# A two-layer gated trunk on eight cores: six weight slots, double gate products, three-deep sample states and a reordered start

**Profiler page.** The page is one execution under the profiler, slowest core; times in us unless marked ns, Lnnn a source line. Parts: engine busy times, 40 slices in busy tenths (PEclk is TensorE's granted clock), DMA queues, the critical chain, the costliest instruction groups (busy, mean ns, idle before and its releaser), DMA issues.

```text
span 2482.4 us, 39180 instructions; the slowest of 8 cores (2461.5 to 2482.4 us)
## 1 busy us (share of the span) xinstructions
PE 2373.5 (96%) x13466; PEld 1173.7 (47%) x13466; DVE 1254.5 (51%) x2084; ACT 842.3 (34%) x1598; POOL 213.3 (9%) x234
## 2 busy tenths in 40 slices
PE   6899889999999999999999988999999999999998
PEld 3444444545445444444454444445454454444444
DVE  3566675334357333443655656643433654333446
ACT  4565564222223111111345655531222331111133
POOL 1032320000000000000011232100000000000000
PEclk9999999999999999999999999999999999999999
DMA  9533926227174040413361366251623722222102
GB/s 189 107 98 103 173 64 150 98 71 150 68 161 78 1 68 1 68 18 60 92 138 43 107 136 132 98 133 69 124 63 115 149 43 35 34 35 34 18 35 111
DMA packets 140394, 215.42 MB, mean 87 GB/s; under 512 B 11403, under 2 KB 121483, under 8 KB 134026
## 3 DMA queue, kind: packets, MB, share of 16 engines
q0 software_dynamic: 82112, 78.46, 22.5%
q1 hardware_dynamic: 58090, 134.45, 15.7%
HBM read 237.80 MB, written 54.00 MB: 118 GB/s over the span
## 4 chain that ended last, share of the span: by engine, by line
PE 84%; DVE 6%; DMA 4%; issue 3%; ACT 3%; SPq 0%; DVEq 0%; POOL 0%; ACTq 0%; POOLq 0%
PE ps L553 41%; PE ps L567 27%; PE ps L818 9%; PE ps L561 3%; DMA Sf<-sgla 2%; DVE pt L1222 2%; PE ps L593 1%; DVE tmp L1238 1%; DMA vec_t<-vecs 1%; PE ps L838 1%; DVE Sf L1413 1%; DMA xt<-xp 1%; DMA gla_s<-Sf 1%; DVE U L1363 0%; ACT lv L958 0%
## 5 line engine op out<-in xcount | busy, mean ns | idle before, releaser
L553 PE MATMUL ps<-hnP,wring 128*128 128x512 bf16 x5120 | 1174.1, 381 | 9.7 <-DVE Sf L1413 3.1
L553 PEld LDWEIGHTS ps<-hnP,wring 128*128 128x128 bf16 x5120 | 500.3, 98 | 592.7 <-issue 23.7
L567 PE MATMUL ps<-wring,a 128*128 128x512 bf16 x2048 | 448.9, 379 | 0.0
L1169 ACT ACTIVATE rl<-ps 128x512 f32<-128x512 f32 x272 | 162.4, 597 | 648.3 <-PE ps L553 547.8
L1556 DVE TENSOR_TENSOR a<-rl 128x512 bf16<-128x512 f32 x256 | 177.2, 692 | 280.0 <-ACT rl L1169 280.0
L567 PEld LDWEIGHTS ps<-wring,a 128*128 128x128 bf16 x2048 | 199.7, 98 | 237.4
L1574 DVE TENSOR_TENSOR h<-h,ps 128x512 f32<-128x512 f32 x272 | 186.7, 687 | 224.8 <-PE ps L567 224.8
L1154 ACT ACTIVATE sg<-ps 128x512 f32<-128x512 f32 x192 | 114.7, 597 | 406.1 <-PE ps L553 406.1
L567 PE MATMUL ps<-wring,hnP 128*128 128x512 bf16 x768 | 188.3, 395 | 15.8 <-DVE U L1363 9.5
L1525 DVE TENSOR_TENSOR tmp<-sg,ps 128x512 f32<-128x512 f32 x136 | 93.5, 687 | 167.2 <-PE ps L818 154.4
L1523 DVE TENSOR_TENSOR acc<-sg,ps 128x512 f32<-128x512 f32 x68 | 46.7, 687 | 174.6 <-PE ps L818 160.9
(11 more groups left out here) (214 smaller groups left out, 2056.7 us busy)
## 6 DMA issues: line engine op xcount, KB each, us to landing
wring<-w_ff POOLq DMA_DIRECT2D x32, 1024.0 KB, 11.7
wring<-w_in POOLq DMA_DIRECT2D x30, 1024.0 KB, 14.2
Sf<-sgla SPq DMA_DIRECT2D x64, 256.0 KB, 3.1
gla_s<-Sf SPq DMA_DIRECT2D x64, 256.0 KB, 2.4
H4s<-H_d SPq DMA_DIRECT2D x16, 1024.0 KB, 4.9
OBs<-OB_d SPq DMA_DIRECT2D x16, 1024.0 KB, 7.6
h_d<-h SPq DMA_DIRECT2D x17, 512.0 KB, 2.6
h<-h_d SPq DMA_DIRECT2D x17, 512.0 KB, 9.2
```

The costliest lines, as they stand in the source:

```text
L553: i = mm(o[:, 0:n], w[:, kt, c0:c0 + 128], hn(b)[:, kt, :], start=kt == 0, stop=kt == KT - 1)
L567: i = mm(o, rows_[:, kt, :], w[:, kt, :], start=kt == 0, stop=kt == kts - 1)
L1169: A(out=rl[n % 4][:, :], in_=bank(st), func=AF.Relu).then_inc(*free(st))
```

**Starting point.**

- time, median of 3 runs: 2482.86 us (2482.18 to 2491.21)
- profiled execution: its own time: 2483.43 us
- its span on the slowest core (core 1): 2482.4 us; the eight cores 2461.5 to 2482.4 us
- TensorE busy: 2373.5 us, 96% of the span
- VectorE, ScalarE, GpSimd busy: 1254.5, 842.3, 213.3 us
- TensorE busy in 0 to 75 us: 50.17 us, granted clock 0.95
- in 75 to 110 us: 27.94 of 35 us, 0.98
- in 202 to 425 us: 200.47 of 223 us, 0.96
- in 1345 to 1641 us: 263.56 of 296 us, 0.96
- in 720 to 1290 us: 569.93 of 570 us, 1.00
- GpSimd idle ahead of the casts `Sinb`, ended by a load of `Sf`: 206.4 us, 36 times

**Computes.**

```
q, k, v, g_out, g_lr, xp, u, vv, gates = split(n @ w_in)
# A: gated linear attention, 4 heads, chunk by chunk
g_log = log_sigmoid(g_lr @ w_gk2 + b_gk) / 16
o, state = gla_mix(q, k, v, g_log, state)
a = (rms_norm(o) * silu(g_out)) @ w_br_a
# B: causal pooling over windows 2, 4, 8, 16;  C: spatial gate in chunks of 128
b = pool_mix(xp) @ w_br_b
c = spatial_gate(gelu(u), gelu(vv)) @ w_br_c
h = h + (sum of sigmoid(gate_i) * branch_i) @ w_out
h = h + relu(rms_norm(h) @ w_ff1)**2 @ w_ff2
```

**Change tried.** The ring has six weight slots in place of seven, which makes room for a second pair of gate products `tmp4` and a third cast `Sinb`. With two pairs, step `B` of tile t waits for GpSimd's product of tile t-2 rather than t-1; the wait for `N` of tile t-1 stays. GpSimd casts sample states two steps ahead instead of one. At the start, the first product of `vS` and the first two of `v` stand between the turnings of tiles 1 to 4, and the weight chunks after the first are asked for when row tile 1 has landed, no longer row tile 3. In the later input norms, each turning comes one slot of the weave later.

```diff
-NSLOT = 7
+NSLOT = 6
@@ def input_norms(slots)
         for i in range(1, 4):
-            slots.put(n + 4 + i, ("T", "i", 0, t + i - 1), ("hx", "i", 0, t + i))
-        slots.put(n + 8, ("T", "i", 0, t + 3))
+            if i > 1:
+                slots.put(n + 4 + i, ("T", "i", 0, t + i - 2))
+            slots.put(n + 4 + i, ("hx", "i", 0, t + i))
+        slots.put(n + 8, ("T", "i", 0, t + 2))
+        slots.put(n + 9, ("T", "i", 0, t + 3))
@@ def timetable()
+    early = [("vS", 0, 0)] + [("v", 0, 0, 0, j) for j in range(3)]
     for t in range(5):
         out += [("norm", "i", 0, t + 2)] if t < 3 else []
         out += [("hx", "i", 0, t + 1)] if t < 4 else []
         out += [("T", "i", 0, t)]
+        if t == 0:
+            out.append(("layer", 0))
+        if 1 <= t < 4:
+            out.append(early[t - 1])
     for l in range(DEPTH):
-        out.append(("layer", l))
-        first = gla_main(l, 0)
+        if l:
+            out.append(("layer", l))
+        first = [st for st in gla_main(l, 0) if st not in early[:3]]
         if l == 0:
             slots = Slots()
             input_norms(slots)
-            first = weave(first, slots) + slots.pop(GLA_SLOTS)
+            first = weave(first, slots)
+            for n in sorted(slots):
+                first += slots[n]
@@ def build(counted)
-    tmp4 = [sba("tmp4_%d" % i, [128, 4, 128], F32, 69 + 2 * i) for i in range(2)]
+    tmp4 = [[sba("tmp4_%d%d" % (p, i), [128, 4, 128], F32, (69, 101)[p] + 2 * i) for i in range(2)] for p in range(2)]
-    Sinb = [sba("Sinb%d" % i, [128, 2, 256], BF16, 96 + i) for i in range(2)]
+    Sinb = [sba("Sinb%d" % i, [128, 2, 256], BF16, (96, 97, 105)[i]) for i in range(3)]
@@ VectorE, step B
+                if t >= 2:
+                    dve.wait_ge(*at("H4m", l, t - 2, h2))
                 if t:
-                    dve.wait_ge(*at("H4m", l, t - 1, h2))
                     dve.wait_ge(*full(("N", l, t - 1, h2)))
@@ GpSimd, start
-        pool.wait_ge(*at("x3", 3))
+        pool.wait_ge(*at("x1", 1))
         for c in range(1, NSLOT):
             load(c)
@@ GpSimd, step sp3 (hp 0)
-                G.tensor_copy(out=Sinb[0][:, :, :], in_=Sf[0][:, :, :]).then_inc(*sig("Sinb", l, 0))
+                for u in range(2):
+                    pool.wait_ge(*at("Sfld%d" % u, l, u))
+                    G.tensor_copy(out=Sinb[u][:, :, :], in_=Sf[u][:, :, :]).then_inc(*sig("Sinb", l, u))
@@ GpSimd, step smp
-                n = u + 1
+                n = u + 2
                 if n < 2 * NSEQ_S:
-                    if n >= 2:
-                        pool.wait_ge(*full(("kvS", l, n - 2)))
+                    if n >= 3:
+                        pool.wait_ge(*full(("kvS", l, n - 3)))
                     pool.wait_ge(*at("Sfld%d" % (n % NSF), l, n))
-                    G.tensor_copy(out=Sinb[n % 2][:, :, :], in_=Sf[n % NSF][:, :, :]).then_inc(*sig("Sinb", l, n))
+                    G.tensor_copy(out=Sinb[n % 3][:, :, :], in_=Sf[n % NSF][:, :, :]).then_inc(*sig("Sinb", l, n))
```

More of the change, by code:

```diff
@@ L393, in build @@
     END = nc.sbuf_usable_end // 32 * 32
-    assert W + 101 * KB <= END, (W + 101 * KB, END)
+    assert W + 109 * KB <= END, (W + 109 * KB, END)
     def sba(name, shape, dt, kb):
@@ L721, in pe_program @@
                         c = (2 * q + hf) * 128 + i * LS
-                        z = mm(o[:, c:c + LS], Sinb[u % 2][:, q, hf * 128:(hf + 1) * 128], kqS[:, 0, h, i * LS:(i + 1) * LS],
+                        z = mm(o[:, c:c + LS], Sinb[u % 3][:, q, hf * 128:(hf + 1) * 128], kqS[:, 0, h, i * LS:(i + 1) * LS],
                                start=False, stop=i == NSEQ_S - 1, skip_group_check=True)
@@ L1376, in dve_program @@
                     dve.wait_ge(*at("hst6", 0))
-                gated(("o", l, t, h2), l, t, h2, go[b % 2][:, 4 * h2:4 * h2 + 4, t % 4 * 128:(t % 4 + 1) * 128], tmp4[h2][:, :, :], sqg[h2])
+                gated(("o", l, t, h2), l, t, h2, go[b % 2][:, 4 * h2:4 * h2 + 4, t % 4 * 128:(t % 4 + 1) * 128], tmp4[t % 2][h2][:, :, :], sqg[h2])
             elif kind == "sp1":
@@ L1649, in pool_program @@
                 pool.wait_ge(*at("rsg", l, t, h2))
-                headnorm(gv, tmp4[h2][:, :, :], rsg[h2]).then_inc(*sig("H4m", l, t, h2))
+                headnorm(gv, tmp4[t % 2][h2][:, :, :], rsg[h2]).then_inc(*sig("H4m", l, t, h2))
             elif kind == "sP":
```

**Forecast.** TensorE was taken as the bound, busy 2373.5 of 2482.4 us, so only its idle time could be won. The terms 5 + 6 + 5 + 2 + 2 - 4 gave 16 us won, 2467 us, range 2446 to 2484 us.

**Outcome.** Run time stayed within half a per cent, down by 0.41%.

The changed kernel takes 2471.08 us in the median of 10 runs (lowest 2468.55), the kernel before 2484.07 us beside it; some runs of both, which these medians hold, were disturbed and are left out of the ratio, which is 0.9959 with a 95% interval of 0.9944 to 0.9974. By that ratio the change wins 10 us, or 0.41%, which is clear of noise. A second series on another chip gave 2467.89 against 2477.77 us, ratio 0.9969 (0.9956 to 0.9983).

What follows compares the result with a forecast made beforehand.

Steps and rivals of the forecast that it cites:

- Later turnings: Turnings after the start come one heavy product later: 6 us won of about 13 us of waits for rows.
- Early products between the first turnings: First 25 us: three products fill TensorE's gaps ahead of turnings, with chunk 0 there in time; 5 us won.
- Earlier requests for the chunks: At the start, asking earlier for chunks after the first makes them compete with row tiles; counted within 5 us won.
- Third cast: TensorE's 15.7 us wait for sample casts: a third won, 5 us, since late state loads stay.
- Doubled gate product: VectorE freed from GpSimd's product of the tile before: 2 us off the 7.2 us attT wait; U's 9.5 us stays.
- Fewer slots: Six weight slots load the last projection chunks later, second output chunk tightest: 4 us lost over both layers.
- Half clock: Shorter TensorE gaps spare some products at half clock (3.6 instead of 1.9 us): 2 us won.

**Why the prediction was right in its direction and range, and wrong in parts.**

The prediction was 2467 us, 16 us won, with a range of 2446 to 2484 us. Measured were 2471.08 us, 10 us won, ratio 0.9959 (0.9944 to 0.9974). The direction and the range held, and the largest term of the sum, the later turnings, was the true one. The chance was set highest on faster by over 0.5%, and the measured 0.41% lies just under that. A second series on another chip gave 0.9969. That the sum missed by no more than 6 us is in part luck: gains that were not there were partly made up for by one gain that was set too small and by a charge that was hardly due.

**The main cause.** The kernel is faster because the later input turnings no longer wait for their rows. In the kernel before, VectorE evicted one turning before it made the next row, and TensorE turned each row right after, so that turning, eviction and next row formed a ring of 2.85 us per tile around a heavy product of 1.7 us. One slot of delay in the weave, the order in which turnings stand among the heavy products, lets VectorE make the next row while TensorE turns the last one: 2.18 us per tile. With this part of the change alone the kernel had a ratio of 0.9975 (0.9964 to 0.9985) and the mean span of the cores fell by 8.8 us, of the 10.0 us that the whole change gave on the same chip (ratio 0.9969). With this part undone and all else kept, it took 1.002 (1.001 to 1.003) of the time before.

**Later turnings, 6 us forecast: right, a little small.** The waits for rows after the first 36 us fell from 13.1 to 7.3 us a core with that part alone, and the first block, up to the first product of the second prompt block, from 108.2 to 100.2 us. Most of the rest is put down to the clock: TensorE stood 4.0 instead of 7.7 us a core at the lower of its two levels in that block, and 3.7 us less at half the clock are worth at most 1.9 us.

**Early products between the first turnings, 5 us forecast: this is the step that failed.** The prediction took the idle time ahead of the first turnings as time to be filled, with chunk 0 there in time, and did not ask what the products behind them wait for next. The products did move: in the second series of the changed kernel the waits for rows in the first 36 us were 6.2 us a core instead of 11.8, and a wait of 2.7 us for the samples' gate input was gone. But 8.6 us of waits for weight chunks came in their place. Chunk 0 was not there: it landed at 22.8 us in the first trace of the changed kernel, and the first early product began right behind it, at 23.0 us. The first product that needs the second chunk started at 40.1 us before and at 38.6 and 40.4 us in the two traces of the changed kernel; that chunk landed at 38.5 us before and at 38.5 and 40.3 us after, so with such a landing at most 1.6 us could be won there. With the early products put back behind the first turnings, and every later turning left after the same product, the ratio was 0.9974 (0.9964 to 0.9984), which the interval does not tell from the changed kernel, and the mean span fell by 9.1 us instead of 10.0.

Moving products to the start also changes the end of the first block, where the prediction expected no product between the last two turnings. Since two products of `v` have left the weave, the last four turnings follow each other with no product between; with the later turnings alone it is the last three. In the second series, core 4:

```profile
96.01 0.61 PE L604 MATMUL ps<-ident_bf,xn 128*128 128x128 bf16 x8 [2.20 <-DVE xn L1291]
97.30 0.61 PE L604 MATMUL ps<-ident_bf,xn 128*128 128x128 bf16 x8 [0.68 <-DVE xn L1291]
99.19 1.01 PE L604 MATMUL ps<-ident_bf,xn 128*128 128x128 bf16 x8 [1.29 <-DVE xn L1291]
100.99 1.01 PE L604 MATMUL ps<-ident_bf,xn 128*128 128x128 bf16 x8 [0.79 <-DVE xn L1291]
```

On average over the cores the last weight chunk of the block is first used at 81.0 us there, and the block ends 17.6 us later. With the later turnings alone the two are 84.8 and 15.4 us, and with the early products put back (the weave as in the changed kernel) 81.8 and 17.6 us. So of the 3.8 us that the changed kernel is ahead at that chunk, 2.2 are lost at the end of the block. A weave that keeps a product between the last turnings was not tried.

**Earlier requests for the chunks.** The prediction saw that they compete with the row tiles, and counted them within the 5 us. No gain is seen: asked for at 13.1 us, the second chunk landed at 38.5 us, asked for at 18.3 us it landed at 38.3 us, and with the old request the ratio was 0.9972 (0.9959 to 0.9985). The DMA engines were busy nearly all that time. Their busy tenths in the changed kernel, second series, core 4, 0 to 75 us in 40 equal slices:

```profile
DMA  0879999999999999999999999999999999999882
```

From about 6 to 70 us every slice shows nine tenths or more. The Trainium skill (DMA: Bandwidth & Descriptors, "Queues, rings and completion order") says that each DMA engine goes round the queue rows that have work, packet by packet. The landings of that trace agree in so far as chunks and row tiles, which have queues of their own, are in flight together: the first chunk was asked for at 1.6 us and landed at 23.2 us, and four row tiles asked for between 2.3 and 11.0 us landed at 12.6 to 20.9 us (averages over the cores). Which packets held a chunk back was not looked into, so that it is the shared DMA engines stays an argument.

**Third cast, 5 us forecast: about 2.5 us of waits a core.** The mechanism was right, the size is doubtful: 15.7 us was the wait of the slowest core, while the mean over the cores was 7.8 us, and 7.0 us in the other trace with two casts. It fell to 4.3 to 5.6 us in all six traces with three casts. On the slowest core of each trace, which sets the time, it was 15.7 and 14.0 us with two casts and 5.8 to 11.8 us with three; but with the storage part alone (six slots, double gate products, three casts) the ratio was 0.9997 (0.9977 to 1.0017) and the mean span fell by 1.3 us. Some 5 us on the slowest core is neither shown nor ruled out by that interval. What holds the casts now is the load, as the prediction said. The idle time of GpSimd ahead of its casts in the first trace of the changed kernel, by what ended it (view of the tile `Sinb`; us, times):

```profile
  DMA Sf<-sgla: 279.5, 53
```

It was 206.4 us in 36 waits in the kernel before. Over the cores the mean is 199.5 us before and 281.7 us in that trace: GpSimd is ready earlier, and then waits longer for the state.

**Doubled gate product, 2 us forecast: nothing found.** The waits for `attT` were 7.6 us a core before and 6.8 to 7.4 us in the kernels that have it, 8.0 us in one that has not; those behind `U` stayed at 9.7 us, as forecast. With the whole storage part alone, the ratio was 0.9997 (0.9977 to 1.0017). This term was not measured by itself.

**Fewer slots, 4 us charged: less than 1 us on average, once some 6 us on one core.** The place was another than feared: not the output chunks, for which no trace shows a wait (the second one of the first layer landed at 700.7 us on average in the first trace of the changed kernel, 12 us before the output product began), but the second half of the branch weights. In the first trace of the changed kernel, on core 4, GpSimd asked for them at 556.55 us, and TensorE stood until they had landed. GpSimd's issue and TensorE's next step, from that core's timeline:

```profile
556.55 0.75 POOL L1617 DMA_DIRECT2D wring<-w_br_c  x1
```

```profile
576.23 0.59 PE L807 MATMUL ps<-wring,wpm_bf 128*128 128x512 bf16 x1 [6.29 <-DMA wring<-w_br_c]
```

That made the merge of this core 304.5 instead of 295.9 us, and this core the slowest, 5.9 us behind the next. In six traces of eight cores with six slots it happened once at that size, and four times at 0.3 to 1.0 us; in the two traces with seven slots never.

**Half clock, 2 us forecast: not shown.** The time at the lower level over the whole span was 45.3 us a core before, and 47.4 and 41.8 us in the two traces of the changed kernel; the eight cores before lie between 34.8 and 59.2 us. The gain in the first block that is told above belongs to the later turnings.

Added up as measured on the mean of the cores: 8.8 us from the turnings and 1.3 us from the storage part make 10.1 us, and the whole change gave 10.0 us. Each of these is uncertain by about 1 us, so nothing is left for the start that these runs could tell; a gain of 1 us there is not ruled out.

**What to carry to other kernels.**

Where two engines hand one tile to and fro, write down who must finish before whom: if a producer evicts the last result before it makes the next input, the hand-over is a ring, and one step of delay in the order of the consumer opens it without any new buffer, provided there are two buffers for the input, as there were here for the rows. Before counting idle time as won, look for the next thing that the freed engine will wait for; here the idle time changed its name from rows to weight chunks. And price a wait from all cores: the slowest core's wait is partly its bad luck in that execution, and another core will have it in the next.

**What was not expected of the hardware.**

A weight chunk asked for at 1.6 us, ahead of every other chunk and of all row tiles but the first, landed only at 22.8 us on average over the cores in the kernel before, behind four row tiles (512 KB each) asked for up to 3.3 us, the last of which landed at 17.9 us. The six chunks behind it, asked for between 18.5 and 22.8 us, landed 8 to 12 us apart (38.5, 46.2, 54.9, 67.1, 74.8 and 82.5 us). In the kernel before this was hidden: only the first two chunks were used soon after landing (2.5 and 1.7 us), the next four 7 to 16 us after it. In the second series of the changed kernel the first four were used 0.1, 0.1, 1.3 and 0.5 us after landing. So up to some 54 us TensorE now runs close behind the landing of its weights, and to win more in this stretch the landings would have to come sooner.
